# Layer 0 attention: values multiplied at 512 columns, three score slots

**Profile.** The page is one execution under the profiler, slowest core; times in us unless marked ns, Lnnn a source line. Parts: engine busy times, 40 slices in busy tenths (PEclk is TensorE's granted clock), DMA queues, the critical chain, the costliest instruction groups (busy, mean ns, idle before and its releaser), DMA issues. The chain is left out here.

```text
span 2690.0 us, 34582 instructions
## 1 busy us (share of the span) xinstructions
PE 2327.4 (87%) x12696; PEld 2048.6 (76%) x12697; DVE 1547.0 (58%) x2069; ACT 1332.6 (50%) x1914; POOL 282.6 (11%) x226
## 2 busy tenths in 40 slices
PE   5685888887899999999767888888787998998997
PEld 4474777777699999999646788788676787787886
DVE  5616555554344433443555544454537987898997
ACT  5624454444244423332464433443346776776776
POOL 0000333331000000000001322222100000000000
PEclk9887988888999999999887888888878998999999
DMA  8311000010123333333630110002019998998997
GB/s 353 133 48 71 24 24 23 0 71 1 71 95 118 141 119 120 138 118 118 268 130 38 59 54 37 37 37 85 1 43 359 360 351 308 351 349 327 362 354 258
DMA packets 43168, 400.21 MB, mean 149 GB/s; under 512 B 6512, under 2 KB 7408, under 8 KB 12912
## 3 DMA queue, kind: packets, MB, share of 16 engines
q1 hardware_dynamic: 39424, 385.21, 37.3%
q0 software_dynamic: 3600, 13.11, 2.0%
HBM read 387.81 MB, written 11.53 MB: 148 GB/s over the span
## 5 line engine op out<-in xcount | busy, mean ns | idle before, releaser
L542 DVE TENSOR_TENSOR w_lo<-raw,w_hi 128x1024 fp32r<-128x1024 f32 (+2 forms) x277 | 324.6, 1188 | 388.6 <-ACT w_hi L537 388.2
L537 ACT ACTIVATE w_hi<-raw 128x1024 fp32r<-128x1024 f32 (+2 forms) x298 | 297.7, 1015 | 393.0 <-PE ps L384 331.5
L1912 DVE TENSOR_TENSOR w_lo<-raw,w_hi 128x1024 fp32r<-128x1024 f32 x302 | 361.9, 1222 | 62.0 <-ACT w_hi L1520 53.8
L1520 ACT ACTIVATE w_hi<-raw 128x1024 fp32r<-128x1024 f32 x302 | 319.0, 1059 | 81.5 <-PE ps L384 66.1
L829 POOL TENSOR_TENSOR p<-p,rinv 128x768 f32<-128x768 f32 (+2 forms) x136 | 158.5, 1165 | 1309.6 <-DVE rinv L817 1309.6
L384 PE MATMUL ps<-xm_hi,w_hi 128*128 128x384 f32 x704 | 239.2, 340 | 10.7 <-DVE xm_lo L592 10.4
L384 PE MATMUL ps<-w_hi,xq_hi 128*128 128x512 f32 (+1 forms) x576 | 229.9, 399 | 15.4 <-issue 14.0
L384 PE MATMUL ps<-xm_lo,w_hi 128*128 128x384 f32 x704 | 235.7, 335 | 0.0
L384 PE MATMUL ps<-xm_hi,w_lo 128*128 128x384 f32 x704 | 235.7, 335 | 0.0
L384 PE MATMUL ps<-w_hi,xq_lo 128*128 128x512 f32 (+1 forms) x576 | 221.1, 384 | 0.0
L384 PE MATMUL ps<-w_lo,xq_hi 128*128 128x512 f32 (+1 forms) x576 | 221.1, 384 | 0.0
(11 more groups left out here) (316 smaller groups left out, 5558.8 us busy)
## 6 DMA issues: line engine op xcount, KB each, us to landing
raw<-stream SPq DMA_DIRECT2D x199, 1536.0 KB, 8.4
raw_e<-stream SPq DMA_DIRECT2D x33, 1536.0 KB, 8.6
biasb<-bias SPq DMA_DIRECT2D x8, 896.0 KB, 4.5
res<-xT SPq DMA_DIRECT2D x1, 3072.0 KB, 10.7
raw<-fourier SPq DMA_DIRECT2D x2, 1536.0 KB, 8.3
rows<-xt SPq DMA_DIRECT2D x1, 2048.0 KB, 7.5
out<-res_t SPq DMA_DIRECT2D x1, 2048.0 KB, 17.9
rows<-zeros SPq DMA_DIRECT2D x1, 512.0 KB, 8.2
```

The source lines that it names most:

```text
L537: act.activation(whi[r][:, 0:cols], src, ACT.Copy).then_inc(hi_ready[r], 1)
L542: dve.tensor_tensor(wlo[r][:, 0:cols], src, whi[r][:, 0:cols].bitcast(F32), ALU.subtract).then_inc(lo_ready[r], 1)
L1520: act.activation(ring_hi[r][:, :], raw_e[s][:, u % 3, :], ACT.Copy).then_inc(ring_hi_ready[r], 1)
L1912: dve.tensor_tensor(ring_lo[r][:, :], raw_e[s][:, u % 3, :], ring_hi[r][:, :].bitcast(F32), ALU.subtract).then_inc(ring_lo_ready[r], 1)
```

**Timings so far.**

| what | value |
|---|---|
| measured | 2686.26 us median of 3 (2682.81 to 2690.34) |
| the profiled execution | 2691.81 us, span 2690.0 us |
| TensorE (PE) busy in the span | 2327.4 us, 87% |
| VectorE (DVE), ScalarE (ACT), GpSimd (POOL) busy | 1547.0, 1332.6, 282.6 us |
| granted TensorE clock, mean | 0.918 |
| first and last copy out of layer 0 attention (L739) | 280.7 and 638.6 us |

**Task.**

```
# q: 12 heads x 96, k: 64 + 32 shared rotary, v: 64
ax = block_attention(q_latent, concat(k_latent, k_ctx), concat(v_latent, v_ctx), scale)  # 512 queries, 768 keys
ac = block_attention(q_ctx, k_ctx, v_ctx, scale)                                         # 256 queries, 256 keys
# block_attention: s = q @ k.T * scale; p = softmax(s); out = p @ v, for blocks of 128 queries
```

**Change tried.** Layer 0 gets attention functions of its own. The turned probabilities of the four latent query blocks of a head lie side by side in a tile of 6 x 512 (one of them per head of the pair; the context blocks' in a tile of 2 x 256). The values of a key tile are multiplied with all 512 columns at once, in groups of two or three key tiles at set steps (`VALUES0`), behind the turn. Scores and turned probabilities rotate over three PSUM slots; the fourth holds the outputs, 512 and 256 columns. Scores wait for the low part of three steps back. The second head's tile lies in two of the raw weight buffers, so a pair's weights are laid out as one run of 1024 columns and loaded into halves of the first buffer, and two of the three loads of the output weights wait for the end of the attention stage.

```diff
@@ -226,16 +226,20 @@
     v0 = b0.pair("v0", [P, 6, P])
     p0 = [b0(f"p0_{i}", [P, T]) for i in range(2)]
     pt0_start = b0.at
-    pt0 = [b0.pair(f"pt0_{i}", [P, T]) for i in range(2)]
+    pt0 = [b0.pair("pt0_0", [P, 6, SEQ]),
+           [place(f"pt0_1_{w}", [P, 6, SEQ], F32R, raw_start + (1 + n) * 3 * U * 4) for n, w in enumerate(("hi", "lo"))]]
+    pt0_end = b0.at
     b0.at = pt0_start
     qx0 = [b0(f"qx0_{h}", [P, T]) for h in range(2)]
     rk0 = b0("rk0", [P, T])
     kx0_0 = b0("kx0_0", [P, T])
-    b0.at = pt0_start + 4 * T * 4
     sqq0 = b0("sqq0", [P, 2, T])
     sqk0 = b0("sqk0", [P, T])
+    kx0 = [kx0_0, b0("kx0_1", [P, T])]
+    assert b0.at <= pt0_end
+    b0.at = pt0_end
     sqr = b0("sqr", [P, T])
-    kx0 = [kx0_0, b0("kx0_1", [P, T])]
+    ptc = b0.pair("ptc", [P, 2, CTX])
         slots_split(AT["pr0"].u)
-        load_list("pr0", [W[TR_PAIR0 + n] for n in range(PAIRS0)], 2)
+        pr0 = AT["pr0"].u
+        for n in range(PAIRS0):
+            if n >= 2:
+                for r in range(3):
+                    sp.wait_ge(lo_ready[r], LO0 + pr0[r] + n - 1)
+            sp.dma_start(raw[0][:, n % 2, :], three(W[TR_PAIR0 + n])[:, 0, :]).then_inc(raw_full[n % 2], 16)
         slots_split(AT["out0"].u)
-        load_list("out0", [W[TR_OUT0 + n] for n in range(3)], 3)
+        for n in range(3):
+            if n == 1:
+                sp.wait_ge(s_phase, 4 * (PHASES["att0"] + 1))
+            load(W[TR_OUT0 + n], n, raw_full)
...
+    def att0_step(j):
+        return divmod(j, 6)
+
+    VALUES0 = {6: [(0, 0, (0, 1))], 7: [(0, 0, (2, 3))], 8: [(0, 0, (4, 5))], 9: [(0, 1, (4, 5))],
+               12: [(1, 0, (0, 1, 2))], 13: [(1, 0, (3, 4, 5))], 14: [(1, 1, (4, 5))]}
+    OUT0 = {9: (0, 0), 10: (0, 1), 13: (1, 0), 14: (1, 1)}
+
+    def att0_pe(pe, i, before, nxt, head):
+        A = a_sem[0]
+        J = 12
+
+        def scores(j):
+            h, b = att0_step(j)
+            pe.wait_ge(A["lo"], i * J + (j + 1))
+            qs = [t[:, h, b * P:(b + 1) * P] for t in q0]
+            for a, e in ([(0, 512), (512, T)] if b < 4 else [(512, T)]):
+                ins = mm3(pe, slot(j % 3, a, e), qs, [t[:, h, a:e] for t in k0], True, True)
+            ins.then_inc(A["s"], 1)
+
+        def turn(j):
+            pe.wait_ge(A["p"], i * J + (j + 1))
+            for n in range(6 if j % 6 < 4 else 2):
+                ins = pe.transpose(slot(j % 3, n * P, (n + 1) * P), p0[j % 2][:, n * P:(n + 1) * P], ident[:, :])
+            ins.then_inc(A["t"], 1)
+
+        def values(h, part, tiles):
+            first, last = ((0, 5), (4, 5))[part]
+            if tiles[0] == first:
+                pe.wait_ge(A["lo"], i * J + (h * 6 + (4, 6)[part] + 3))
+                pe.wait_ge(A["oev"], i * 4 + (2 * h + part + 3))
+            src = (pt0[h], ptc)[part]
+            out = (slot(3, 0, 512), slot(3, 512, 768))[part]
+            for kt in tiles:
+                ins = mm3(pe, out, [t[:, kt, :] for t in v0], [t[:, kt - first, :] for t in src], kt == first, kt == last)
+            if tiles[-1] == last:
+                ins.then_inc(A["o"], 1)
+
+        for j in range(J + 3):
+            if j < J:
+                before(j)
+                scores(j)
+            if j == J + 1 and nxt:
+                head(nxt[0])
+            if 1 <= j <= J:
+                turn(j - 1)
+            for what in VALUES0.get(j, []):
+                values(*what)
+
+    def att0_act(act, i, nxt, head):
+        A = a_sem[0]
+        J = 12
+
+        def out(h, part):
+            act.wait_ge(A["o"], i * 4 + (2 * h + part + 1 + NPT[0]))
+            rows = slice(h * 64, h * 64 + 64)
+            a, e = ((0, SEQ), (SEQ, T))[part]
+            act.activation(mix0[rows, ds(i, 1), a:e], slot(3, a, e)[rows, :], ACT.Copy).then_inc(A["oev"], 1)
+
+        for j in range(J + 3):
+            if j == J + 2 and nxt:
+                head(nxt[0])
+            if j in OUT0:
+                out(*OUT0[j])
+            if j < J:
+                h, b = att0_step(j)
+                a, c = 0 if b < 4 else 512, j % 8
+                act.wait_ge(A["neg"], i * J + (j + 1))
+                act.wait_ge(A["t"], i * J + (j + 1))
+                act.activation(p0[j % 2][:, 0:T - a], slot(j % 3, a, T), ACT.Exp, bias=nneg[:, c:c + 1],
+                               scale=rq[:, h * 6 + b:h * 6 + b + 1], accum_out=rsum[:, c:c + 1]).then_inc(A["exp"], 1)
+            if 1 <= j <= J:
+                act.wait_ge(A["t"], i * J + (j + 2))
+                dst, src = turned0(j - 1)
+                act.activation(dst[0], src, ACT.Copy).then_inc(A["hi"], 1)
+            if 3 <= j <= 5 and nxt:
+                pair_hi(act, 0, *nxt, ROLE_ORDER[j - 3])
+
+    def turned0(j):
+        h, b = att0_step(j)
+        dst = ([t[:, :, b * P:(b + 1) * P] for t in pt0[h]] if b < 4
+               else [t[:, :, (b - 4) * P:(b - 3) * P] for t in ptc])
+        return dst, slot(j % 3, 0, T if b < 4 else CTX).rearrange("p (t c) -> p t c", c=P)
+
+    def att0_dve(dve, i, nxt):
+        A = a_sem[0]
+        J = 12
+
+        for j in range(J + 2):
+            if j < J:
+                h, b = att0_step(j)
+                a, c = 0 if b < 4 else 512, j % 8
+                dve.wait_ge(A["s"], i * J + (j + 1))
+                dve.reduce_max(nmax[:, c:c + 1], slot(j % 3, a, T), AX).then_inc(A["max"], 1)
+                dve.wait_ge(A["max"], i * J + (j + 1))
+                dve.tensor_scalar(nneg[:, c:c + 1], nmax[:, c:c + 1], rq[:, h * 6 + b:h * 6 + b + 1], -1.0,
+                                  ALU.mult, ALU.mult).then_inc(A["neg"], 1)
+            if j >= 2:
+                dve.wait_ge(A["hi"], i * J + (j - 1))
+                dst, src = turned0(j - 2)
+                dve.tensor_tensor(dst[1], src, dst[0].bitcast(F32), ALU.subtract).then_inc(A["lo"], 1)
+            if j < J:
+                dve.wait_ge(A["exp"], i * J + (j + 1))
+                dve.reciprocal(rinv[:, c:c + 1], rsum[:, c:c + 1]).then_inc(A["inv"], 1)
+            if 3 <= j <= 5 and nxt:
+                pair_lo(dve, 0, *nxt, ROLE_ORDER[j - 3])
...
+        pe.sem_inc(a_sem[0]["lo"], 3)
 
         def mods_pe(l):
 
@@ -997,7 +1122,7 @@
         def head0(i):
 
             A, u = a_sem[0], AT["pr0"].u
-            pe.wait_ge(A["oev"], i * 12 + 2)
+            pe.wait_ge(A["lo"], i * 12 + 1)
             pe.wait_ge(lo_ready[1], i + (u[1] + LO0 + 1))
 
             for a, b in pieces(T):
@@ -1005,17 +1130,19 @@
                           True, True)
             ins.then_inc(used[1], 1)
             pe.wait_ge(lo_ready[0], i + (u[0] + LO0 + 1))
+            pe.wait_ge(A["lo"], i * 12 + 2)
             queries0(i, 0).then_inc(A["qm"], 1)
 
         def pair0(i, nxt):
             A, u = a_sem[0], AT["pr0"].u
-            pe.wait_ge(A["oev"], i * 12 + 4)
+            pe.wait_ge(A["oev"], i * 4 + 4)
 
             pe.wait_ge(A["ksq"], i + 1)
             for a, b in pieces(T):
                 pe.matmul(slot(3, a, b), ones64[:, :], sqk0[:, a:b], start=True, stop=False)
                 ins = pe.matmul(slot(3, a, b), onesr[:, :], sqr[:, a:b], start=False, stop=True)
             ins.then_inc(A["ks"], 1)
+            pe.wait_ge(A["lo"], i * 12 + 3)
             queries0(i, 1).then_inc(used[0], 1)
             pe.wait_ge(lo_ready[2], i + (u[2] + LO0 + 1))
             pe.wait_ge(A["kstd"], i + 1)
@@ -1044,7 +1171,7 @@
                     pe.wait_ge(A["klo"], i * 2 + 2)
                     pe.wait_ge(A["qlo"], i * 2 + 2)
 
-            att_pe(pe, 0, i, before, nxt, head0)
+            att0_pe(pe, i, before, nxt, head0)
 
         head0(0)
         pairs(pe, 0, pair0)
@@ -1375,7 +1502,7 @@
                 act.activation(k0[0][:, h, :], kx0[h][:, :], ACT.Copy).then_inc(A["khi"], 1)
             act.wait_ge(A["qx"], i * 2 + 2)
             act.activation(q0[0][:, 1, :], qx0[1][:, :], ACT.Copy).then_inc(A["qhi"], 1)
-            att_act(act, 0, i, nxt, head0)
+            att0_act(act, i, nxt, head0)
 
         for r in ROLE_ORDER:
             pair_hi(act, 0, 0, 0, AT["pr0"].f[0], r)
@@ -1658,7 +1785,7 @@
                 dve.wait_ge(A["qsq"], i * 2 + (h + 1))
                 dve.tensor_tensor(qx0[h][:, :], slot(1 + h, 0, T), csg[:, :], ALU.mult).then_inc(A["qx"], 1)
 
-            dve.wait_ge(A["o"], i * 12 + NPT[0])
+            dve.wait_ge(A["o"], i * 4 + 1)
             queries(0)
             dve.wait_ge(A["kstd"], i + 1)
             dve.reciprocal(rk0[:, :], rk0[:, :]).then_inc(A["rk"], 1)
@@ -1682,7 +1809,7 @@
             dve.tensor_tensor(v0[1][:, :, :], slot(3, 0, T), v0[0][:, :, :].bitcast(F32), ALU.subtract
                               ).then_inc(A["vlo"], 1)
             dve.wait_ge(A["rqd"], i + 1)
-            att_dve(dve, 0, i, nxt)
+            att0_dve(dve, i, nxt)
...
-        triple(q, np.concatenate([ka, kb], axis=1), v)
+        triple(np.concatenate([q, ka, kb, v], axis=1))
```

(9 more changed lines are left out.)

**Predicted.** In layer 0 attention no engine is full; each step is a chain over four engines. Longer pair ends, less a little gained in the steps, sum to 5 x 2.5 + 2 = +14 us: 2700 us, range 2674 to 2722.

**After the run.** Slower: a run takes 1.3% more time than it did.

The changed kernel takes 2723.36 us (median of 4 runs, 2721.32 to 2724.36), the kernel before 2687.64 us beside it: ratio 1.0134, 95% interval 1.0116 to 1.0152. It is 36 us slower; the prediction was 2700 us with a range up to 2722.

A forecast was written before the change was run, and what follows sets the result against it.

The forecast's parts named there:

- the shorter ring: Layer 0 wide steps: with three slots, scores wait for pt_lo of three steps back, 3.4 us a wide step.
- The saved TensorE work is off the path: Layer 0 attention: about 9 us of TensorE freed per pair, 53 us over six, little of it on the path.
- The twelve steps the same within 1.5 us: Layer 0 attention, each pair: its twelve steps come out the same within 1.5 us.
- Values behind the turn cost about 0.6 us in each of three steps: Steps 6 to 8 of a pair: values now sit ahead of the next scores, costing about 0.6 us each.
- Three steps in the middle of a pair stay set by ScalarE, VectorE and the weight splits: Steps 3 to 5 of a pair: pace still set by ScalarE, VectorE and the weight splits; no size given.
- About 3 us more at the end of a pair: End of a pair: 4.9 us of values left instead of 1.3, adding about 3 us before the next pair's preparation.
- The sum, +14 us: Whole kernel: added end-of-pair time less a little gained in the steps, 5 x 2.5 + 2 = +14 us.
- The strongest way to the other side, scores and turns running ahead: Layer 0 attention: freed TensorE lets them run ahead, 4 us per pair off, 24 us less, 2662 us; faster overall 0.22.
- The later load of the output weights is hidden: After layer 0 attention: the later load of the output weights hides behind the split.
- order: Rival in the follow-ups: values exposed behind the turn, and more of them left at a pair's end; no chance given.

**Why the prediction was wrong.**

The main cause of the measured 36 us is the TensorE clock. The change takes about 9 us of TensorE work per pair of heads out of a chain that the other engines set, and with three slots in place of four scores wait longer for a slot, so TensorE waits more. Over five pairs of the attention stage of layer 0 its idle time grew from 59.0 to 102.8 us: by 27.0 us in waits for GpSimd ahead of the turn (the transposes of the probabilities), and by 18.4 us in waits of scores for the low part that frees their slot (waits of TensorE, the kernel before, then the kernel after):

```profile
engine line waited for: us in total, times, longest us
PE ps L707 <- POOL p L829: 18.9, 21, 2.7
PE ps L384 <- DVE pt_lo L783: 3.0, 8, 0.5
```

```profile
engine line waited for: us in total, times, longest us
PE ps L861 <- POOL p L953: 45.9, 33, 2.7
PE ps L388 <- DVE pt_lo L938: 21.4, 21, 2.1
```

It was granted a mean clock of 0.79 instead of 0.90 there. Where the lower level fell on scores and values, they took 0.43 us instead of 0.23 us per 512 columns. With spare matmuls put into the waits, and nothing else moved, the granted clock came back to 0.89 and the kernel took 2702.4 us instead of 2723.4: 21 of the 36 us. Each pair walks twelve steps, each with one maximum on VectorE. The clock returned to 1.00 from the 4th to the 7th maximum of a pair and at its end, and these two stretches gave 3.2 of the 3.4 us per pair. The Trainium skill ("TensorE: Matmul & The Clock Gate", "What's actually happening") says that a monitor of how busy the array has been passes either half or all of the clock pulses. By that rule more waiting can give more time at 1.2 GHz; the traces agree, with a granted clock of 0.50 from 430 to 440 us of the changed kernel and 1.00 in the same stretch with the waits filled.

The second cause is the shorter ring. With the three slots put alone into the kernel before, and all the old value work left, the kernel took 2708.5 us instead of 2689.7. The two figures, 21 and 19 us, overlap, since the ring alone came with a lower clock too (0.88 in the stage). Where both kernels were granted 1.00, from the 4th to the 10th maximum of four pairs, the ring cost 1.3 us a pair; that is its price without the clock.

Point by point:

- **The saved TensorE work is off the path: right.** 9 us per pair were counted at full clock, and no stretch but the last two narrow steps (6.5 to 5.4 us) got shorter by more than 0.1 us. TensorE's busy time fell by 12.7 us in five pairs instead of 45; at the lower level the matmuls that remain take longer. A little was on the path: with the waits filled, at a clock of 1.00 as before, the 4th to the 7th maximum took 10.3 us instead of 10.8.
- **The twelve steps the same within 1.5 us: wrong.** They took 39.1 us a pair instead of 36.7 (first to twelfth maximum). With the waits filled they took 37.8, inside the band: 1.3 of the 2.3 us are the clock. The rest is not nothing either. The prediction set 3.4 us for a wide step with three slots beside 3.35 us, the mean over wide and narrow steps, and so priced the ring at nothing. But the fourth wide step, which had taken 2.5 us in four of the five pairs, took 3.5 us, and the ring put alone into the kernel before lengthened the steps by 2.3 us a pair. The 40.2 us behind that mean also end at the low part of the eleventh step; the twelfth starts 1.7 us later (VectorE, kernel before):

```profile
442.98 0.42 DVE L783 TENSOR_TENSOR pt_lo<-ps,pt_hi 128x256 fp32r<-128x256 f32 x1 [1.23 <-ACT pt_hi L765]
```

- **Values behind the turn cost about 0.6 us in each of three steps: near.** The three steps that hold them took 11.2 us with the waits filled, and 9.8 us when the values were also put ahead of the turn: 1.4 us where 1.8 were forecast.
- **Three steps in the middle of a pair stay set by ScalarE, VectorE and the weight splits: wrong.** The 4th to the 7th maximum took 11.4 instead of 10.8 us, at a granted clock of 0.64 to 0.73 instead of 1.00, and 10.3 us with the waits filled. So TensorE has a part in setting them.
- **About 3 us more at the end of a pair: low, and it would have been high.** It was 3.9 us (19.4 against 15.4), and 1.8 us with the waits filled. Of the values left there, those behind the last turn started at the higher clock in the third pair and met the lower one 1 us later.
- **The sum, +14 us: a term was missing.** The step that failed is that every matmul was priced at the spacing of the kernel before (0.23 us per 512 columns), though the same change takes away work that kept the clock up. The runs showed 0.43 us where the clock fell, and 21 us for it. With the waits filled the kernel was 2702.4 us against 2689.7 beside it, +13 us, near the forecast sum, but partly by luck: the steps were 1.1 us longer than before where a little shorter was forecast, and the end 1.8 us longer where 3 were. The trace before already showed that the clock falls inside this stage, in the preparation of a pair, where TensorE was busy 10.8 of 17.0 us at a granted clock of 0.76 (windows, kernel before: start and end, length, then the busy time of PE, PEld, DVE, ACT and POOL, the clock, DMA), and I did not use it:

```profile
383.00:400.00 17.00, 10.81 (x64) 9.52 (x63) 12.79 (x10) 9.43 (x12) 4.94 (x3) 0.76 0.00 0
```

- **The strongest way to the other side, scores and turns running ahead:** it did not happen; wide scores waited for the low part of three steps back instead, 0.88 and 1.77 us for instance in the third pair of the changed kernel.
- **The later load of the output weights is hidden: right.** TensorE's work in the 61 us from about the start of the following split was the same, 50.47 us.

What stays open: the remaining 13 to 15 us are not split cleanly into ring and order. With the ring alone the stage took 15 us more, 4 us of it in a sixth pair that met a low clock (14.6 us for three steps at 0.62). Values ahead of the turn in the first head gave back 8 us of the stage, and, with waits filled, values ahead everywhere gave 4 us of it, but the kernel took 2702.0 us, as with the filling alone. The terms share waits, and each moves the clock. Spare matmuls in the kernel with three slots alone were not tried; they would show how much of its 19 us is the clock. A fourth slot with 512-column outputs was not tried, since the outputs fill the fourth. The spare matmuls were placed by hand at the waits of one trace, so 21 us is what this filling gave back, not an exact price of the clock.

**What to carry to other kernels.**

When TensorE work is removed in a stage that other engines pace, price the remaining matmuls at both clock levels (here 0.23 and 0.43 us per 512 columns), and widen the range to hold the lower one. Work put in front of a wait can hide where the same work behind it is exposed; in the middle of a pair that gave 1.1 to 1.4 us over three steps, and at the end of a pair, where the clock was at its lower level for part of the time, it gave nothing. A kernel that spare matmuls in its waits make faster has a clock loss, and that test costs a few lines. And a limit that binds wide steps is to be set beside the wide steps of the trace, not beside a mean over all.

**What the runs showed of the hardware.**

I had not expected the clock to fall between waits this short. In the third pair of the changed kernel the granted clock is 1.00 from 423 us on, 0.90 from 429 to 430 us and 0.50 from there to 440 us. Between 423 and 430 us TensorE waited four times, each under 1.4 us, with bursts of matmuls between (timeline of TensorE, the first instruction after each wait):

```profile
423.72 0.50 PE L388 MATMUL ps<-k_hi,q_hi 128*128 128x512 f32 x1 [0.88 <-DVE pt_lo L938]
...
425.72 0.88 PE L861 MATMUL ps<-ident,p 128*128 128x128 f32 x6 [0.66 <-POOL p L953]
427.22 0.39 PE L388 MATMUL ps<-k_hi,q_hi 128*128 128x256 f32 x1 [0.62 <-DVE pt_lo L938]
...
429.21 1.02 PE L861 MATMUL ps<-ident,p 128*128 128x128 f32 x6 [1.37 <-POOL p L953]
```

Values moved into a wait, with the others left unfilled, brought no higher clock: it was 0.79 in the stage with the first head's values ahead of the turn, and 0.76 with all of them. Pairs of one execution differ by 1.9 to 3.7 us without the filling (3.4 us already in the kernel before) and by 1.2 us with the waits filled and the order left.
